# A decoder layer with expert rows: second key search moved up, marks moved off GpSimd, 20 rows with second dots

**Trace summary.** How to read it: one execution, slowest core, us unless ns; L and a number is a source line. 1 busy time by engine, 2 the same in 40 slices (tenths; PEclk the granted TensorE clock), 3 DMA queues, 4 the chain that set the end, 5 groups by cost and what they waited for, 6 DMA issues and landing times. The chain is left out here.

```text
span 310.4 us, 3906 instructions; the slowest of 8 cores (291.4 to 310.4 us)
## 1 busy us (share of the span) xinstructions
PE 206.3 (66%) x1266; PEld 104.0 (33%) x1266; DVE 211.4 (68%) x674; ACT 76.8 (25%) x201; POOL 83.1 (27%) x88
## 2 busy tenths in 40 slices
PE   8999999999524920851199038398587678206674
PEld 4784554666413810230136012162122223002111
DVE  3647745445602999999957899939999998344361
ACT  3345346111003213261611012401011203002123
POOL 1200000001771000673344107252224344602400
PEclk9999999999955965776579859687768987756979
DMA  7999999999999998039329997999999999999930
GB/s 152 301 324 322 339 321 349 339 336 334 309 307 343 344 336 297 1 113 280 149 97 282 327 358 236 301 333 343 346 342 348 340 344 342 347 325 315 327 148 34
DMA packets 16535, 88.70 MB, mean 286 GB/s; under 512 B 2599, under 2 KB 3879, under 8 KB 7420
## 3 DMA queue, kind: packets, MB, share of 16 engines
q0 software_dynamic: 9520, 63.81, 61.6%
q1 hardware_dynamic: 6996, 24.66, 24.4%
HBM read 91.50 MB, written 0.26 MB: 296 GB/s over the span
## 5 line engine op out<-in xcount | busy, mean ns | idle before, releaser
L463 PE MATMUL Q<-ring,w_diag 128*64 128x512 f32 x256 | 77.8, 752 | 63.3 <-ACT w_diag L891 63.3
L463 PEld LDWEIGHTS Q<-ring,w_diag 128*64 128x64 f32 x256 | 20.5, 168 | 107.5 <-ACT w_diag L891 75.4
L1126 POOL DMA_INDIRECT ring<-experts,expert x28 | 28.2, 1008 | 90.5 <-DMA wq<-w_query 57.5
L1126 POOL DMA_INDIRECT ring<-experts,fetched x34 | 33.8, 994 | 47.4 <-PE Q L463 39.0
L1434 DVE CUSTOM_DVE_ANT_0 y_rows<-ring,Q 128x1024 f32<-128x1024 f32 x26 | 31.7, 1218 | 9.1 <-DMA ring<-experts,fetched 8.9
L1434 DVE CUSTOM_DVE_ANT_0 ring<-ring,Q 128x1024 f32<-128x1024 f32 x28 | 32.5, 1216 | 0.0
L891 ACT ACTIVATE acts<-dots,ss 128x4 f32<-128x4 f32 (+2 forms) x16 | 4.8, 297 | 92.9 <-DVE dots L1434 92.9
L1105 POOL TENSOR_TENSOR marks<-oh,mark_no 128x1024 bf16<-128x1024 bf16 (+1 forms) x5 | 12.6, 2529 | 39.2 <-DVE oh L1491 39.2
L463 PE MATMUL Q<-wq,hT 128*64 128x128 f32 x256 | 19.3, 291 | 5.3 <-issue 5.2
L891 ACT ACTIVATE w_diag<-small_t,weight 128x64 f32<-128x64 f32 x64 | 17.0, 337 | 18.0 <-DVE weight L1447 9.2
L1440 DVE CUSTOM_DVE_ANT_0 products<-ring,Q 128x1024 f32<-128x1024 f32 x16 | 19.5, 1217 | 0.6 <-issue 0.6
(11 more groups left out here) (267 smaller groups left out, 309.5 us busy)
## 6 DMA issues: line engine op xcount, KB each, us to landing
wq<-w_query SPq DMA_DIRECT2D x8, 1024.0 KB, 19.3
w_conv<-w_conv SPq DMA_DIRECT2D x12, 512.0 KB, 15.6
x<-x_cols SPq DMA_DIRECT2D x8, 264.0 KB, 7.4
w_out_conv<-w_out SPq DMA_DIRECT2D x2, 1024.0 KB, 21.2
w_out_att<-w_out SPq DMA_DIRECT2D x2, 1024.0 KB, 24.4
w_first_t<-w_first SPq DMA_DIRECT2D x8, 208.0 KB, 7.6
w_uq_t<-w_uq SPq DMA_DIRECT2D x1, 768.0 KB, 12.5
ring<-experts,fetched POOLq DMA_INDIRECT x34, 17.7
```

The costliest lines, as they stand in the source:

```text
L463: return nc.tensor.matmul(out, lhsT, rhs, start=start, stop=stop)
L1126: nc.gpsimd.indirect_dma_start(ring[:, n % SLOTS, :], None, experts_d, bass.IndirectOffsetOnAxis(ap=index, axis=0), bounds_check=NK * NK - ...
```

**Timings so far.**

| | before |
|---|---|
| time, median of 3 | 314.87 us |
| time of the profiled execution | 312.26 us |
| span of the profiled core | 310.4 us (cores: 291.4 to 310.4) |
| TensorE busy | 206.3 us, 66% |
| VectorE busy | 211.4 us, 68% |
| ScalarE busy | 76.8 us, 25% |
| GpSimd busy | 83.1 us, 27% |
| DMA | 88.70 MB, 286 GB/s over the span |
| of it, expert rows | 63.81 MB |

**Reference program.**

```python
s1 = einsum('blhd,nd->blhn', q[..., 0, :], keys1)      # 8 heads, 128 keys on each side
s2 = einsum('blhd,nd->blhn', q[..., 1, :], keys2)
v1, i1 = top_k(s1, 16); v2, i2 = top_k(s2, 16)
cand = v1[..., :, None] + v2[..., None, :]             # 16 x 16
best, flat = top_k(cand, 16)
expert = i1[flat // 16] * 128 + i2[flat % 16]          # 16 experts for each token and head
gate = softmax(best)
act = gelu(einsum('bthkd,btd->bthk', u[expert], x))
h = h + einsum('bthk,bthkd->btd', gate * act, v[expert])
y = rms_norm(h) * final_g
```

**Modification.** On TensorE the second search follows the first at once, ahead of the spreading of the tokens. VectorE chooses pairs 0 and 1, marks block 0, dots rows 0 to 3, then chooses pair 2, dots rows 4 to 7, and marks and chooses pair 3 behind them. The marks with the row's number, five products on GpSimd before, are made by ScalarE (blocks 0 to 2, one instruction for each row) and by VectorE (blocks 3 and 4). TensorE adds rows 4 to 7 ahead of the marks, and reads all cells in one piece behind rows 8 to 11. MAINS goes from 16 to 20, and the mates' gates are routed by one matmul for each row in place of two, ahead of rows 20 to 23. GpSimd's wait for the last query weights is dropped.

```diff
 MATCHED = ROWS - FIRST_MATCHED
-MAINS = 16
+MAINS = 20
 MARK = 80
...
-        def gate_columns(s):
-            at = MATCHED * (s % (MAINS // 2))
-            return slice(at, at + MATCHED)
+        def routed_gates(s):
+            place, at = s // (MAINS // 4), 2 * MATCHED * (s % (MAINS // 4))
+            return bank(2 + place // 2, place % 2)[:, at:at + 2 * MATCHED]
...
             search(0)
+            search(1)
...
                 for i in blocks:
-                    pe.wait_ge(marks_numbered, i + 1)
                     pe.wait_ge(marks_valued, i + 1)
...
                 for i in range(MAINS // FOUR):
-                    pe.wait_ge(match_taken, mates_placed(PART * (i // 2 + 1)))
+                    pe.wait_ge(match_taken, mates_placed(FOUR * (i + 1)))
                     if i >= 2:
...
                 for s in range(MAINS):
-                    for half in range(2):
-                        a = 64 * half
-                        last = mm(bank(2 + s // (MAINS // 2), half)[:, gate_columns(s)], mate_rows[a:a + 64, s, :].bitcast(f32), gate_all[a:a + 64, :],
-                                  True, True)
+                    last = mm(routed_gates(s), mate_rows[:, s, :].bitcast(f32), gate_halves[:, :, :].rearrange("p h n -> p (h n)"), True, True)
                 last.then_inc(match_summed, 1)
...
-            search(1)
             search(2)
...
             early = BLOCKS[EARLY][0]
+            add_rows(*GROUPS[1])
             turn_marks(0, early)
...
             turn_marks(early, MATCHED)
-            add_rows(*GROUPS[1])
             sum_marks(range(EARLY, len(BLOCKS)))
-            read_cells(0, 4)
             add_rows(*GROUPS[2])
-            read_cells(4, MATCHED // FOUR)
+            read_cells(0, MATCHED // FOUR)
             for n in range(3, BEFORE - 2):
...
             turn_mates()
+            route_gates()
             add_rows(*GROUPS[BEFORE - 2])
-            route_gates()
             for n in range(BEFORE, BEFORE + PAIRED):
...
                     sc.wait_ge(keys_marked, second_marked(i))
-                    act(marks[:, gs, 1, :], oh2[:, gs, :], ACT.Copy, scale=own_id[:, 0:1]).then_inc(marks_valued, 1)
+                    last = act(marks[:, gs, 1, :], oh2[:, gs, :], ACT.Copy, scale=own_id[:, 0:1])
+                    if i < EARLY:
+                        for g in range(*BLOCKS[i]):
+                            last = act(marks[:, g, 0, :], oh2[:, g, :], ACT.Copy, scale=float(MARK + g))
+                    last.then_inc(marks_valued, 1)
...
             take_query(0)
+            take_query(1)
             sc.wait_ge(final_spread, 1)
             act(final_gain[:, :], bank(3, 0), ACT.Copy).then_inc(final_ready, 1)
-            take_query(1)
             gate_of(0)
+            gate_of(1)
             take_query(2)
-            gate_of(1)
+            gelu_of(0)
+            diag_of(0)
             take_query(3)
             gate_of(2)
-            gelu_of(0)
-            diag_of(0)
+            gelu_of(1)
+            diag_of(1)
             early = BLOCKS[EARLY][0]
...
             value_marks(range(EARLY, len(BLOCKS)))
-            gelu_of(1)
-            diag_of(1)
+            gelu_of(2)
+            diag_of(2)
             copy_held()
-            for n in range(2, BEFORE - 2):
+            for n in range(3, BEFORE - 2):
                 gelu_of(n)
...
                 if k == 1:
-                    nc.gpsimd.iota(own_ids[:, 0, :], [[256, MATCHED]], base=0, channel_multiplier=1).then_inc(counted, 1)
-                    nc.gpsimd.iota(own_ids[:, 1, :], [[1, MATCHED]], base=MARK, channel_multiplier=0).then_inc(counted, 1)
+                    nc.gpsimd.iota(own_ids[:, :], [[256, MATCHED]], base=0, channel_multiplier=1).then_inc(counted, 1)
                 pool.wait_ge(x_loaded[k], 16)
                 nc.gpsimd.tensor_copy(own_x[:, k, :], x[:, k, HALO:OWN]).then_inc(own_kept, 1)
-            def number_marks(blocks):
-
-                for i in blocks:
-                    gs = slice(*BLOCKS[i])
-                    pool.wait_ge(keys_marked, second_marked(i))
-                    nc.gpsimd.tensor_tensor(marks[:, gs, 0, :], oh2[:, gs, :], mark_no[:, gs].unsqueeze(2).broadcast_to([128, gs.stop - gs.start, NK]),
-                                            ALU.mult).then_inc(marks_numbered, 1)
-
             for n in range(ROWS - TAIL):
                 p, j = row_at(n)
-                if n == SLOTS:
-                    number_marks(range(0, EARLY))
-                if n == SLOTS + FOUR:
-                    number_marks(range(EARLY, len(BLOCKS)))
                 if n == FIRST_MATCHED:
...
                     pool.wait_ge(chosen, n // PART + 1)
-                if n == 1:
-
-                    pool.wait_ge(wq_loaded[PAIRS - 1], 32)
                 if n >= SLOTS:
...
-                dve.wait_ge(counted, 4)
+                dve.wait_ge(counted, 3)
                 V.tensor_copy(iota_bf[:, :], iota)
...
                 V.tensor_scalar(tokens_bf[:, :, :], iota[:, 0:TOK].unsqueeze(1).broadcast_to([128, 2, TOK]), 1.0, None, ALU.add)
-                V.tensor_copy(mark_no[:, :], own_ids[:, 1, :])
-                chain(V.tensor_copy(own_id[:, :], own_ids[:, 0, :]))
+                chain(V.tensor_copy(own_id[:, :], own_ids[:, :]))
                 V.tensor_scalar(own_pair[:, :], own_id[:, :], float(2 * 256 * MARK), None, ALU.add)
...
                                     ALU.is_equal).then_inc(keys_marked, 1)
+                    if i >= EARLY:
+                        for g in range(*BLOCKS[i]):
+                            V.tensor_scalar(marks[:, g, 0, :], iota_bf[:, :], key2[:, g:g + 1], float(MARK + g), ALU.is_equal, ALU.mult)
                     V.tensor_tensor(oh1[:, gs, :], iota_bf[:, :].unsqueeze(1).broadcast_to(shape), key1[:, gs].unsqueeze(2).broadcast_to(shape),
...
+                V.memset(gate_halves[:, :, :], 0.0)
                 chain(V.scalar_tensor_tensor(is_main[:, :], other[:, 0:MAINS], float(256 * MATCHED), is_main[:, :], ALU.is_lt, ALU.mult))
...
                     chain(V.tensor_tensor(mate[:, :], other[:, 0:MAINS], is_main[:, :], ALU.mult))
+                for half in range(2):
+                    a = 64 * half
+                    V.tensor_copy(gate_halves[a:a + 64, half, :], gate_all[a:a + 64, :])
                 V.tensor_scalar(mate_part[:, 0, :], mate[:, :], TOK - 1, None, ALU.bitwise_and)
...
                 chain(V.scalar_tensor_tensor(mate_token[:, :], mate_part[:, 0, :], 1.0, is_main[:, :], ALU.add, ALU.mult))
-                for a in range(0, MAINS, PART):
-                    shape = [128, PART, 2 * TOK]
-                    V.tensor_tensor(mate_at[:, a:a + PART].rearrange("p s a t -> p s (a t)"),
+                for a in range(0, MAINS, FOUR):
+                    shape = [128, FOUR, 2 * TOK]
+                    V.tensor_tensor(mate_at[:, a:a + FOUR].rearrange("p s a t -> p s (a t)"),
                                     tokens_bf[:, :, :].rearrange("p a t -> p (a t)").unsqueeze(1).broadcast_to(shape),
-                                    mate_token[:, a:a + PART].unsqueeze(2).broadcast_to(shape), ALU.is_equal).then_inc(match_taken, 1)
+                                    mate_token[:, a:a + FOUR].unsqueeze(2).broadcast_to(shape), ALU.is_equal).then_inc(match_taken, 1)
                 V.scalar_tensor_tensor(gate_kept[:, :], skip[:, :], 0.0, gate_all[:, :], ALU.is_equal, ALU.mult)
...
                 for s in range(a, b):
-                    routed = Q[2 + s // (MAINS // 2)][:, :].rearrange("p (h n) -> p h n", h=2)[:, :, gate_columns(s)]
                     if s >= PART:
                         dve.wait_ge(match_taken, gates_taken_over(s - PART + 1))
-                    V.scalar_tensor_tensor(halves(picked[:, s % PART, 0:2 * MATCHED]), halves(iota[:, 0:2 * MATCHED]), mate_column[:, s:s + 1], routed,
+                    V.scalar_tensor_tensor(picked[:, s % PART, 0:2 * MATCHED], iota[:, 0:2 * MATCHED], mate_column[:, s:s + 1], routed_gates(s),
                                            ALU.is_equal, ALU.mult, accum_out=mate_gate[:, s:s + 1]).then_inc(match_taken, 1)
...
             choose(1)
-            choose(2)
+            make_numbers()
+            mark_keys(range(0, 1))
             dve.wait_ge(x2_done, 1)
             dot_rows(0)
-            make_numbers()
-            for p in range(3):
+            for p in range(2):
                 gates_of_pair(p)
             weigh(0)
-            mark_keys(range(0, EARLY))
+            choose(2)
+            dot_rows(1)
+            weigh(1)
+            gates_of_pair(2)
+            mark_keys(range(1, EARLY))
             choose(3)
             mark_keys(range(EARLY, len(BLOCKS)))
-            dot_rows(1)
             gates_of_pair(3)
-            weigh(1)
             dot_rows(2)
```

(12 more changed lines are left out.)

**Estimate beforehand.** The prediction took the DMA engines to bound the core whenever enough rows are in flight, with the loss in earlier transfer gaps. Sum: 314.9 - 12 - 1.5, about 301.5 us; forecast 302 us, range 295 to 309.

**After the run.** Change in run time: -3.9%.

The changed kernel takes 302.61 us, the median of 4 runs (302.01 to 303.58), where the kernel before takes 314.78 us (314.55 to 315.75) in the same comparison: ratio 0.9605, 95% interval 0.9545 to 0.9665. That is 12.2 us less. The profiled execution took 303.11 us, with a span of 301.1 us on core 5, now the slowest. The profiled execution of before took 312.26 us, 2.5 us under the median of this comparison, so the two profiles show 9.3 us (spans of 310.4 and 301.1 us) of the 12.2 us.

A forecast was written before the change was run, and what follows sets the result against it.

The forecast's parts named there:

- 12 us for row 26: Issue of row 26, held behind TensorE waiting for weights: predicted some 12 us earlier, taken off the total time.
- 1.5 us for skipped fetches: Expert row transfers: with 20 rows with second dots, some 60 more row fetches skipped, saving about 1.5 us.
- transfers bound the core from row 26 on: After the early gaps: DMA engines limit the core, share 0.99 at 240 to 260 us, at 342 GB/s.
- other work: TensorE before the second choice: the rest of the second search stood behind it, so VectorE idled 15.75 us.
- The first dots: VectorE's dots of the first four rows: predicted about 15 us earlier.
- the first hole: Early transfers before row 14: a 12 us gap that closes because row 14 goes out while the first 14 rows land.
- The gaps left: Transfers at the last choice and at the cells: gaps remain, as rows 8 to 15 still wait; 6 and 7 us.
- The second dots and small work: VectorE, 20 rows with second dots: four more dots of 1.217 us, with small work about 7 us in all.
- VectorE's slack: VectorE after 260 us: spare time there takes the added dots, small work and some 3 us of marks.
- VectorE as the limit: Before 260 us: VectorE, with 10 us more work, frees slots late, giving 318 us; chance of slower 0.06.

**Why the prediction was right.**

The prediction said 302 us, in a range of 295 to 309 us, and 302.61 us was measured. The sum held, in part by luck: its 12 us for row 26 were reached by counting holes in the transfers, with a wrong reason for the wait behind them, and the hole that it closes turned out to be worth little; its 1.5 us for skipped fetches are not shown.

**The main cause.** Before the change, the second key search ran on TensorE and ScalarE while the first 14 rows of experts were being transferred. On cores 4 to 7 these engines nearly stood still there, at 81 to 97 us on core 7: TensorE made one to three matmuls and then stood for up to 1.50 us, and ScalarE waited 10.59 and 7.88 us ahead of two small copies. VectorE waited 15.75 us for that search. The change makes the search before this slow stretch begins. With only this one move put back, the changed kernel took 313.43 us, where the kernel before took 316.9 us on that chip; with only this one move made, the kernel before went to 310.21 us. So it alone is 6.7 us of the gain of 10.7 us (on one chip) to 12.2 us (on another), and without it all the rest brings 3.5 us. That the burst of the first row gathers brings the slow stretch is shown by the kernel before with row 1 and those behind it held back 10 us: on core 5 the slow matmuls began 10 us later, at 92 us instead of 82, the second choice started at 83 us, and the time fell from 316.84 to 308.63 us. In the kernel before (core 7), the changed one (core 5) and the one with the rows held (core 5) the stretch ends some 4 us behind the issue of row 13. Whether GpSimd's issue of these rows or their transfers does it, what is held back in the other engines, their instructions, their semaphores or something else, and why cores 0 to 3 are spared, stays open; the trace says "issue" and "remote" and no more.

The Trainium skill, "Runtime: NRT & Kernel Launch", section "Instruction fetch mechanics", says that every engine's sequencer fetches its next page of instructions through a DMA queue of its own while it executes, mostly hidden. The profile of before lists two queues of the kind instruction on core 7, with 10 and 9 packets in all, of which one each falls in the 17 us from 80 to 97 us; whether one of them was held up behind the rows, no run here shows.

**Row 26 sets the end.** The prediction had transfers bound the core from row 26 on, and let that row go out 12 us earlier. It went out 11.1 us earlier on core 7 (175.11 for 186.20 us). Over eight profiles of seven kernels the time from that row to the end of the slowest core's span was 124.2 to 127.5 us, while the row itself moved by 10 us. What decides it is VectorE, which on core 7 after is busy 9.2 to 9.8 of 10 us in six of the eight stretches from 105 to 185 us (4.64 and 8.81 us in the other two, where it waits for the cells, 4.75 us at the longest).

**Wrong: why VectorE waited.** The prediction put the 15.75 us down to TensorE having the rest of that search behind other work. The other work ends at 77.46 us on core 7. Core 0 has the same work in the same order and starts its second choice at 83.14 us without a wait. For the same reason the prediction did not see that the second choice would itself be slowed: in the changed kernel it takes 17.5 us on core 5 (81.83 to 99.3 us) against 9.5 us for the first. The first dots still came 15 us earlier, as predicted (101.47 us for 116.84 us on core 7), because the third choice was moved behind them as well.

**Right to see, but not worth its size: the first hole.** The prediction said that the hole of 12 us in the transfers at 124 us would close because row 14 goes out in time, and it did (DMA share 0.99 for 0.00). But with the marks back on GpSimd the hole was open again (share 0.06), row 14 went out at 132.04 us, and the kernel took 306.48 us, against 306.17 us for the changed kernel beside the same level of before (304.4 us by its first ratio). So this hole, with the marks, is worth 0.3 to 2 us and not its 12 us. Transfers that are late early on are made up before row 26; the hole simply moves. On core 1, which has no slow stretch, the change brought row 14 forward by 12 us and row 26 by only 1.5 us, and the core gained 3.0 us.

**Sizes.** The gaps left were put at 6 and 7 us. On core 7 the shares after give 6.7 us at 145 to 155 us, 8.4 us at 165 to 175 us and 2.0 us behind, 17 us in all; the idle time went from some 27 to 17 us, 10 us less, close to what row 26 gained. The skipped fetches came as estimated: core 7 moved 63.31 MB instead of 63.81 MB, 61 rows of 8 KB. The 1.5 us for them are not shown: with 16 rows instead of 20 the kernel took 306.04 us, but that run is uncertain by some 4 us. The profiles hint at some 1 us, as the time from row 26 to the end is 124.1 to 124.5 us in the mean of eight cores with 20 rows and 125.4 to 125.9 us with 16. The second dots and small work cost nothing that can be seen either, as the prediction said of VectorE's slack.

**The risk that did not come.** VectorE as the limit, with 318 us, would have needed the added dots to count. With the added dots taken away the kernel took 306.04 us, no gain that the run can see, though it can't exclude one of 1 or 2 us.

**What is left of the gain**, 3.5 us without the search, was not taken apart further. The traces show one part of it: four of VectorE's one-hot products took 9.1 us before, as three of them ran slower (up to 2.92 us) with GpSimd's mark products beside them, and 4.9 us after; the marks that VectorE took over cost 2.8 us of that. The Trainium skill, "GPSIMD Engine Reference", section "Specifications", says that GpSimd's SBUF interfaces are shared with VectorE and contend with VectorE instructions that have two SBUF inputs; the trace agrees, 2.92 us beside a mark product and 1.22 us alone. The three slowed ones of core 7 (2.06, 2.91 and 2.92 us) each ended 1.08 us behind the mark product beside them, while one-hot products that had started ahead of a mark product took their usual 1.21 us: it looks like a wait for the mark product's end, not like a slower run.

**What to carry to other kernels.**

Look at what the engines do in the microseconds after a burst of gathers starts. A short chain between TensorE, ScalarE and VectorE placed there took 21 us on core 7 (77.46 to 98.44 us) and 5 us on core 0 (78.03 to 83.14 us); moving it ahead of the burst gained 6.7 us here, and holding the burst back 8.2 us. When a ring catches up later, the first hole in its transfers can be nearly free (at most some 2 us for a hole of 12 us here); find the row whose issue marks the end of the last hole, and follow what releases that one. Compare a late core with an early one of the same program before believing a story about the order of the work.

**What the runs showed of the hardware.**

- The burst of the first 14 row gathers slowed TensorE, ScalarE and VectorE on cores 4 to 7 for some 15 us, with stands of mostly 1.1 to 2.6 us between single instructions, and of 14.32 us on ScalarE with the rows held, and not on cores 0 to 3. The transfers' share alone does not do it: on core 5 after, VectorE began 17 instructions at 85 to 95 us (DMA share 0.99, 317 GB/s) and 53 at 105 to 115 us, when no row was issued and the first rows still came in (share 0.97, 333 GB/s).
- A VectorE product with two inputs in SBUF that ran beside a GpSimd product of its kind took up to 2.92 us instead of 1.22 us and ended 1.08 us behind it.
- Holding 13 row gathers back by 10 us made the kernel before 8.2 us faster (308.63 for 316.84 us), though the DMA engines of core 5 then moved 253 and 188 GB/s in the two stretches from 75 to 95 us, where they had moved 316 and 328 GB/s.
- The same kernels are not equally fast on every chip: the changed kernel took 302.61 us on one and 306.17 us on another, the kernel before 314.78 and 316.84 us.
